# Projection column tiles spread over other stages, output gates pipelined over ScalarE, and first operands loaded one stage ahead

## The edit

The tiles of `Side` are dealt out anew: convolution 7 to 6, delta-prompt 8 to 5, delta-sample 0 to 4, rotation 3 to 2, retention-prompt 0 to 1, retention-sample 0 to 3, gate B 3 to 0; the small projection keeps 2 and gate A 1. The gate stages take their sums of squares on ScalarE, one token tile at a time, with scaling and transposing following tile by tile; the gains are loaded at the start of the program. The first weight chunk of stream A, stream B and the branches is loaded at once in the stage ahead, into one tile kept for it; the conv state, the masks and the rotary table are loaded during a stream.

```diff
-SIDE_BESIDE = {"ba": 2, "cv": 7, "dp": 8, "gate_a": 1, "rope": 3, "gate_b": 3}
+SIDE_BESIDE = {"ba": 2, "cv": 6, "dp": 5, "ds": 4, "gate_a": 1, "rope": 2, "rp": 1, "rs": 3, "gate_b": 0}
...
+def load_early(sp, loads, sem):
+
+    for dst, src in loads:
+        sp.dma_start(dst, src).then_inc(sem, 16)
+    wait(sp, sem, 16 * len(loads))
...
@@ stream
-                            for n in range(PARTS):
+                            for n in range(PARTS if first_raw is None else 0):
                                 sp.dma_start(raw[0][:, part(n), :], job.w[:, part(n), 0:WCOLS]).then_inc(w_first[n], 16)
...
@@ Side.quarters
-        for _ in range(count):
+        for _ in range(min(count, 2 * self.halves - self.quarter)):
...
@@ small_projection
                 side.on_sync(sp)
+                load_early(sp, early, early_loaded)
...
@@ delta_sample
                 for n in range(0, NS, 2):
                     sp.dma_start(S[:, n:n + 2, :, :].rearrange("p b h v -> p (b h) v"),
                                  a["state_delta"][0, n:n + 2].rearrange("b h k v -> k (b h) v")).then_inc(loaded[n // 2], 16)
+                side.on_sync(sp)
                 for n in range(0, NS, 2):
                     sp.wait_ge(upd, n + 2)
...
                 pe.matmul(k.pb[0][:, 0:2 * BH], k.ones[0:NS, :], bgs[:, :, :, :].rearrange("p n b h -> p (n b h)"),
                           start=True, stop=True).then_inc(sums, 1)
+                side.quarters(pe, 2 * side.halves - NS - H)
                 for b in range(NS):
...
+                    side.quarters(pe, 1)
+                side.quarters(pe, H)
                 pe.wait_ge(upd, NS)
...
@@ gate_and_turn
-                sp.dma_start(g[:, :], gn.to_broadcast([P, width])).then_inc(loaded, 16)
+                load_early(sp, early, early_loaded)
                 side.on_sync(sp)
...
+                def scale(t, r):
+                    dve.wait_ge(rooted, t + 1)
+                    own.fence(dve.reciprocal(ss[0:r, t, :], ss[0:r, t, :]))
                     dve.wait_ge(gained, t + 1)
...
+                    for h in range(H):
+                        e = slice(h * width, (h + 1) * width)
+                        ins = dve.scalar_tensor_tensor(o_tok[0:r, t, e], o_tok[0:r, t, e], ss[0:r, t, h:h + 1],
+                                                       gate[0:r, t, e], ALU.mult, ALU.mult)
+                    ins.then_inc(ready, 1)
...
+                staggered(scale, lower)
...
+                def square(t, r):
+                    for h in range(H):
+                        ins = act.activation(sq[0:r, h, :], heads(o_tok, t, r)[:, h, :], ACT.Square, scale=width ** -0.5,
+                                             accum_out=ss[0:r, t, h:h + 1])
+                    fence(act, ins, squared, t + 1)
+                    act.activation(ss[0:r, t, :], ss[0:r, t, :], ACT.Sqrt, bias=k.eps[0:r, :]).then_inc(rooted, 1)
...
+                if side.halves:
+                    side.round(act, 0)
+                    side.round(act, 1)
+                act.wait_ge(cleared, 1)
+                square(0, ROWS[0])
+                square(1, ROWS[1])
+                for q in range(side.halves):
+                    side.take(act, q)
+                for t, r in enumerate(ROWS):
+                    upper(t, r)
+                    if t + 2 < NT:
+                        square(t + 2, ROWS[t + 2])
...
@@ retention_prompt
                              a["state_ret"][0].rearrange("b h k v -> k (b h) v")).then_inc(loaded, 16)
+                side.on_sync(sp)
                 sp.wait_ge(loaded, 16)
...
                     if t + 1 < NCH:
                         scores(t + 1)
+                    side.quarters(pe, side.halves // 2)
                     pe.wait_ge(a_done, t + 1)
...
@@ retention_sample
+                side.on_sync(sp)
                 for n in range(0, NS, 2):
                     sp.wait_ge(upd, n + 2)
...
+                    side.quarters(pe, 1)
+                side.quarters(pe, 2 * side.halves - NS)
                 pe.wait_ge(upd, NS)
```

More of the change, by code:

```diff
@@ L194, in load_constants @@
     k.ba_w = k.sb("ba_w", [P, DC, 2 * H])
+    k.gn_a, k.gn_b = k.sb("gn_a", [P, DK]), k.sb("gn_b", [P, DV_B])
     n = 2 * H * P + H + NS * NS
@@ L359, in stream @@
 @phase
-def stream(k, name, jobs, extra=()):
+def stream(k, name, jobs, extra=(), first_raw=None):
     nc = k.nc
@@ L367, in stream @@
     with ExitStack() as ctx:
-        raw = [k.sb(f"{name}_raw{b}", [P, DC, WCOLS], F32, ctx) for b in range(2)]
+        raw = [first_raw if b == 0 and first_raw is not None else k.sb(f"{name}_raw{b}", [P, DC, WCOLS], F32, ctx) for b in range(2)]
         whi = [k.sb(f"{name}_whi{b}", [P, DC, WCOLS], F32R, ctx) for b in range(2)]
@@ L457, in _ @@
                 for n in range(PARTS):
-                    act.wait_ge(w_first[n], 16)
+                    if first_raw is None:
+                        act.wait_ge(w_first[n], 16)
                     act.activation(whi[0][:, part(n), :], raw[0][:, part(n), :], ACT.Copy).then_inc(first_hi, 1)
@@ L549, in __init__ @@
         self.tiles = range(before, before + SIDE_BESIDE[name])
-        self.halves = 2 * SIDE_BESIDE[name]
+        self.halves, self.quarter = 2 * SIDE_BESIDE[name], 0
         self.k, (self.w, self.hi, self.lo, self.dram) = k, k.side_operands
@@ L553, in __init__ @@
         sb = lambda n, s, dt=F32: [k.sb(f"{name}_{n}{b}", s, dt, ctx) for b in two]
+        if not self.halves:
+            return
         self.raw, self.w_hi, self.w_lo = sb("w_raw", [P, DC, P]), sb("w_hi", [P, DC, P], F32R), sb("w_lo", [P, DC, P], F32R)
@@ L576, in on_sync @@
             sp.dma_start(self.dram[:, tile:tile + 1, :], self.result[n % 2][:, :, :]).then_inc(self.stored[n % 2], 16)
-        for b in range(2):
+        for b in range(2 if self.halves else 0):
             wait(sp, self.stored[b], 16 * ((len(self.tiles) + 1 - b) // 2))
@@ L633, in side_column, with first_chunk @@
     return COL_QK_B + tile * P if tile < 2 * H else COL_SEL_A + (tile - 2 * H) * P
+def first_chunk(w, c0):
+    return columns(w, c0, WCOLS)
 def columns(w, c0, n):
@@ L654, in small_projection @@
 @phase
-def small_projection(k, pre, hi, lo, beta, logd):
+def small_projection(k, pre, hi, lo, beta, logd, early):
     nc = k.nc
@@ L737, in convolve @@
 @phase
-def convolve(k, a, o, pre, k_tok, v_tok):
+def convolve(k, a, o, pre, k_tok, v_tok, st):
     nc = k.nc
@@ L795, in _ @@
             def _(pe):
-                pe.wait_ge(loaded, 16)
                 for c in range(CT):
@@ L898, in delta_prompt @@
 @phase
-def delta_prompt(k, a, o, pre, k_tok, v_tok, beta, logd):
+def delta_prompt(k, a, o, pre, k_tok, v_tok, beta, logd, masks):
     nc = k.nc
@@ L1163, in delta_sample @@
             ("own", "e_done", "spread", "sums", "ready", "kv", "upd", "dv", "omm", "stored", "taken"))
+        side = Side(k, "ds", ctx)
         ch = lambda c: pre[:, c:c + H, NP_TOK:T]
@@ L1175, in _ @@
                 sp.wait_ge(stored, 8 * NS)
+            @block.gpsimd
+            def _(pool):
+                side.on_gpsimd(pool)
             @block.scalar
@@ L1179, in _ @@
                 act.activation(eg[:, :], logd[0:NS, 4, :], ACT.Exp).then_inc(e_done, 1)
+                side.on_scalar(act)
             @block.vector
@@ L1234, in gate_and_turn @@
 @phase
-def gate_and_turn(k, a, name, o_tok, gate, gn, width, hi, lo):
+def gate_and_turn(k, a, name, o_tok, gate, gn, width, hi, lo, early=()):
     nc = k.nc
@@ L1240, in gate_and_turn @@
     with ExitStack() as ctx:
-        g = k.sb(name + "_gain", [P, width], F32, ctx)
-        sq = k.sb(name + "_sq", [P, W], F32, ctx)
+        sq = k.sb(name + "_sq", [P, H, width], F32, ctx)
         ss = k.sb(name + "_ss", [P, NT, H], F32, ctx)
-        loaded, gained, own_s, summed, rooted, ready, turned, hi_done, lo_done = (k.sem(name + "_" + n) for n in
-            ("loaded", "gained", "own", "summed", "rooted", "ready", "turned", "hi_done", "lo_done"))
+        early_loaded, gained, own_s, squared, rooted, ready, turned, hi_done, lo_done, cleared = (k.sem(name + "_" + n) for n in
+            ("early", "gained", "own", "squared", "rooted", "ready", "turned", "hi_done", "lo_done", "cleared"))
         heads = lambda x, t, r: x[0:r, t, :].rearrange("p (h e) -> p h e", h=H)
         side = Side(k, name, ctx)
+        ahead = side.halves // 2
         with nc.Block() as block:
@@ L1265, in _, with lower @@
                 own = Own(dve, own_s)
[L1266 to L1274, removed]
-                    dve.wait_ge(gained, t + 1)
-                    dve.tensor_tensor(o_tok[0:r, t, :], o_tok[0:r, t, :], gate[0:r, t, :], ALU.mult).then_inc(ready, 1)
-                q = 0
-                for t, r in enumerate(ROWS):
+                def scale(t, r):
+                    dve.wait_ge(rooted, t + 1)
+                    own.fence(dve.reciprocal(ss[0:r, t, :], ss[0:r, t, :]))
+                    dve.wait_ge(gained, t + 1)
+                    for h in range(H):
```

(65 more changed lines are left out.)

18 lines of the change are left out of this document (4 added, 14 removed).

## What the kernel has to compute

```
xn   = rmsnorm(x);  proj = xn @ w_in          # columns: qkv_a 1536, gate_a 512, b_a/a_a 8, q_b/k_b 1024,
                                              #          v_b 1024, gate_b 1024, sel_a 1024, sel_b 1024
A: causal conv + silu, l2norm(q, k), gated delta rule (4 heads, 128 x 128 state)
B: rotary on q, k, retention (4 heads, 128 x 256 state)
o_a  = rmsnorm(o_a) * gn_a * silu(gate_a);  o_b = rmsnorm(o_b) * gn_b * silu(gate_b)
m    = sigmoid(sel_a) * (o_a @ w_br_a) + sigmoid(sel_b) * (o_b @ w_br_b)
h    = x + m @ w_out
q    = rmsnorm(h) @ w_q; top 16 of 128 x 128 product keys for 8 heads; gate = softmax(best)
h    = h + sum_k gate_k * gelu(<hn, u[e_k]>) * v[e_k]
y    = rmsnorm(h)           # outputs: y, and the conv, delta and retention states
```

## Baseline

| | |
|---|---|
| median of three runs | 2611.62 us (2605.42 to 2616.17) |
| the profiled execution | 2608.37 us, span 2606.6 us |
| TensorE matmul busy | 1958.2 us, 75% of the span |
| VectorE busy | 1361.3 us, 52% |
| GpSimd busy | 1251.7 us, 48% |
| ScalarE busy | 577.5 us, 22% |
| mean granted TensorE clock | 0.927 |

### One profiled run, no edit

The page is one execution under the profiler, slowest core; times in us unless marked ns, Lnnn a source line. Parts: engine busy times, 40 slices in busy tenths (PEclk is TensorE's granted clock), DMA queues, the critical chain, the costliest instruction groups (busy, mean ns, idle before and its releaser), DMA issues.

```text
span 2606.6 us, 24977 instructions
## 1 busy us (share of the span) xinstructions
PE 1958.2 (75%) x8692; PEld 1204.3 (46%) x8692; DVE 1361.3 (52%) x2783; ACT 577.5 (22%) x1167; POOL 1251.7 (48%) x1083
## 2 busy tenths in 40 slices
PE   4988698779785986958776777766777667676778
PEld 3988697469644976843222222222223222222222
DVE  2144443531546424984566566656666666665541
ACT  4223122022102424222121121112212121211212
POOL 0011110010103002577777777777777777777774
PEclk8998799579877997979999999999998999999999
DMA  3321110231322323899999999999999999999997
GB/s 104 97 54 38 44 50 13 77 119 49 95 87 80 122 98 98 274 318 370 362 377 350 359 386 360 376 356 370 372 381 344 352 366 369 362 377 350 366 384 268
DMA packets 247130, 636.91 MB, mean 244 GB/s; under 512 B 21071, under 2 KB 106383, under 8 KB 246626
## 3 DMA queue, kind: packets, MB, share of 16 engines
q0 software_dynamic: 149760, 545.33, 56.0%
q1 hardware_dynamic: 97258, 90.18, 11.0%
HBM read 617.59 MB, written 17.93 MB: 244 GB/s over the span
## 4 chain that ended last, share of the span: by engine, by line
POOL 26%; DMA 12%; PE 9%; issue 9%; DVE 3%; another core or an unknown queue 1%; ACT 0%; POOLq 0%; DVEq 0%
POOL v_row L1661 13%; POOL ex_u_row L1656 13%; DMA v_row<-in_peer_v,ex_eidx 12%; PE ps L1712 7%; DVE ex_u_row L1870 2%; PE ps L535 1%; PE ps L536 0%; PE ps L537 0%; DVE ex_w_lo L1804 0%; PE ps L1699 0%; DMA ex_u_row<-in_peer_u,ex_eidx 0%; PE ps L1694 0%; ACT ex_w_hi L1739 0%; DVE ex_hot L1855 0%
## 5 line engine op out<-in xcount | busy, mean ns | idle before, releaser
L1712 PE MATMUL ps<-v_row,ex_spread 128*128 128x512 f32 (+1 forms) x2080 | 1033.0, 625 | 406.1 <-DMA v_row<-in_peer_v,ex_eidx 320.0
L1870 DVE CUSTOM_DVE_ANT_0 ex_u_row<-ex_u_row,x_ffn 128x1024 f32<-128x1024 f32 x512 | 626.1, 1228 | 536.1 <-DMA ex_u_row<-in_peer_u,ex_eidx 489.7
L1712 PEld LDWEIGHTS ps<-v_row,ex_spread 128*128 128x128 f32 (+1 forms) x2080 | 359.4, 190 | 1062.8 <-DMA v_row<-in_peer_v,ex_eidx 671.6
L1661 POOL DMA_INDIRECT v_row<-in_peer_v,ex_eidx x512 | 576.1, 1125 | 193.8 <-issue 125.5
L1656 POOL DMA_INDIRECT ex_u_row<-in_peer_u,ex_eidx x512 | 561.6, 1097 | 212.6 <-issue 149.9
L1756 ACT ACTIVATE ex_spread<-square,ret_tables 128x128 f32<-128x128 f32 (+1 forms) x520 | 185.2, 393 | 774.7 <-PE ps L1712 400.9
L328 POOL TENSOR_TENSOR x_ffn<-norm_xn,norm_gains_row 128x1024 f32<-128x1024 f32 (+1 forms) x5 | 14.0, 2807 | 179.9 <-ACT norm_xn L283 179.9
L584 POOL TENSOR_TENSOR dp_w_lo<-dp_w_raw,dp_w_hi 128x1024 fp32r<-128x1024 f32 x8 | 19.2, 2408 | 166.9 <-ACT dp_w_hi L610 166.9
L535 PE MATMUL ps<-proj_b_whi,x_lo 128*128 128x256 f32 (+1 forms) x320 | 90.7, 283 | 9.4 <-DVE proj_b_wlo L476 9.4
L584 POOL TENSOR_TENSOR cv_w_lo<-cv_w_raw,cv_w_hi 128x1024 fp32r<-128x1024 f32 x7 | 16.9, 2422 | 155.5 <-ACT cv_w_hi L610 155.5
L1750 ACT ACTIVATE ret_tables<-ret_tables 128x16 f32<-128x16 f32 (+1 forms) x33 | 7.1, 216 | 380.0 <-DVE ret_tables L1870 241.5
(11 more groups left out here) (394 smaller groups left out, 3604.3 us busy)
## 6 DMA issues: line engine op xcount, KB each, us to landing
wq_raw<-in_peer_wq SPq DMA_DIRECT2D x16, 512.0 KB
ex_u_row<-in_peer_u,ex_eidx POOLq DMA_INDIRECT x512
v_row<-in_peer_v,ex_eidx POOLq DMA_INDIRECT x512
proj_a_raw<-in_w_in SPq DMA_DIRECT2D x7, 1024.0 KB, 5.1
proj_b_raw<-in_w_in SPq DMA_DIRECT2D x7, 1024.0 KB, 5.3
dp_w_raw<-in_w_in SPq DMA_DIRECT2D x8, 512.0 KB
S_sample<-in_state_ret SPq DMA_DIRECT2D x1, 4096.0 KB
out_ret_s<-S_sample SPq DMA_DIRECT2D x4, 1024.0 KB, 4.5
```

Of the source, the lines that this page charges most:

```text
L1661: pool.indirect_dma_start(v_row[:, n % RING, :], None, a["peer_v"][0], bass.IndirectOffsetOnAxis(ap=index_of(n), axis=0)).then_inc(v_loade ...
L1712: ins = pe.matmul(k.pv[t % 2][0:r, c, :], spread[:, n % RING, 0:r], v_row[:, n % RING, c * 512:(c + 1) * 512], start=first, stop=last)
L1870: dve.tensor_tensor_reduce(u, u, x, 1.0, 0.0, ALU.mult, ALU.add, coef[:, n:n + 1]).then_inc(dotted, 1)
```

## Timing with the edit

Run time went up by 1.4%.

The changed kernel takes 2644.9 us (median of 10, 2634.09 to 2651.76) against 2607.93 us before (median of 10): a ratio of 1.0135 (95% interval 1.0111 to 1.0159), slower by some 35 us. The profiled execution took 2642.61 us, with a span of 2640.8 us against 2606.6 us.

What follows compares the result with a forecast made beforehand. Every stage ends at a barrier, so the prediction summed changes in stage lengths, TensorE's total work unchanged: -42.5 + 40.5 = -2 us, nothing measurable. It predicted 2610 us, range 2588 to 2631.

Steps and rivals of the forecast that it cites:

- retention-sample: Retention-sample stage: gains three column tiles, and its stores go behind them: +7 us.
- its staying at 0.50 there: Delta-sample loop, strongest way to slower: clock stays 0.50, each of eight pieces costs over 2 us, kernel about 2628 us.
- Retention-prompt: Retention-prompt stage: tile queued behind the 4 MB state, first piece near 725 us rather than 710: +16 us.
- Delta-sample: Delta-sample stage: tile queued behind 2 MB, four pieces ahead of the loop, which does not lengthen as clock rises: +14 us.
- Gate B: Output gate B stage: without its three tiles, estimated 25 us instead of 47.1 us: -22 us.
- The branches: Branch stage after gate B: first weights already on chip save TensorE about 5.5 of its 8.9 us wait.
- convolution: Convolution stage: loses one load wait and one tile's lower half on GpSimd (2.4 us): -4.5 us.
- delta-prompt: Delta-prompt stage: drops three tiles, about 0.6 us in each of 12 steps: -6 us.
- rotation: Rotation stage: loses one load wait and one tile's lower half on GpSimd, like the convolution: -4.5 us.
- gate A with its stream: Gate A and the stream after it: its tile now waits behind a 1 MB load: +2 us.
- the small projection: Small projection and its stream: +1.5 us.

## Review

### Why the prediction was wrong

- **The main cause.** The forecast was -2 us; the profiled span grew by 34.2 us. Of these 36 us, 25 lie in retention-sample, which, given three column tiles, grew from 49.6 to 81.5 us where +7 us had been forecast. For each sample its loop alternates products that contract over 8 rows with one piece (12 matmuls over 128 rows) of a column tile, and TensorE stayed at a granted clock of 0.50 (1.2 GHz) through it although it was busy 8.00 of every 8.00 us; a sample took 6.61 us instead of 3.41. With the 8-row products widened to 128 rows and nothing else in the loop altered, the clock was 1.00 (2.4 GHz), a sample took 3.15 us, the stage 57.2 us and the kernel 2614.7 us, 1.0040 times the kernel before instead of 1.0135. That stage is 7.6 us over the old one, close to the +7 of the forecast. This is no proof of the forecast's working, which gives no terms for the 7 us, but it is the size that the stage has at the full clock.
- **The step that failed** is the sentence that retention-sample gains three tiles, with its stores behind them, for +7 us. It says nothing of TensorE's clock in that loop. The forecast asked about the clock in the other sample loop only, delta-sample's, expected the added matmuls to lift it there, and named its staying at 0.50 there as the risk. In delta-sample it rose to 1.00 and a sample took 3.58 us instead of 4.0, as expected. What the forecast feared happened in the other loop, which had shown the same busy share and clock before the change (8.00 of 8.00 us at 0.50).
- **Not the amount of work.** With all twelve pieces moved behind that loop, the stage took 65.3 us instead of 81.5; with four of them moved from behind it to ahead of it, 62.1 us, the clock staying at 1.00 through the unchanged loop at 3.53 us per sample. The pieces and products are the same, in another order, and the clock at which most of them ran differs.
- **Retention-prompt was +21.0 us, not +16.** The mechanism was right, the size short. The forecast had the tile's load wait behind the 4 MB state; TensorE waited 16.2 us for the tile's low half. The other 4.8 us, by subtraction, had no term in the sum; how they divide between the pieces, their copies and the clock (0.79 from 727 to 740 us) was not tried. With the tile's load issued ahead of the 4 MB state, the wait was 5.9 us, the stage 44.0 us instead of 55.8, and the kernel took 2630.7 us (1.0086 times the kernel before).
- **Delta-sample was +17.4 us, not +14.** The forecast had its tile wait behind the 2 MB state, with four pieces ahead of the loop. Along the timeline, that wait and the four pieces delayed VectorE's first operation on a result by 13.8 us (23.7 us into the stage instead of 9.9), the loop, with the clock at 1.00, gave 2.2 us back, and the end of the stage, with pieces still to do and the state's stores behind the tiles' stores, took 5.8 us more. But with the four pieces moved behind the loop that delay was gone and the stage was still 66.7 us instead of 68.8. So the wait ahead of the loop is not what the four tiles cost here: without it the stage ends nearly as late.
- **Gate B gave 19.4 us, not 22.** Most of it is the three tiles leaving: with the tiles in their old places the pipelined gate took 45.0 us, against 27.7 us without them and 47.1 us before. The first four scaling operations took 8.63 us on VectorE while GpSimd multiplied the gains, against 1.67 us for later ones. The Trainium skill (SBUF — State Buffer, section "SBUF: two separate sides") calls the port pair that VectorE and GpSimd share an exclusive lock, held for a whole instruction; these durations agree with it. Whether this is the missing 2.6 us was not tried; in the kernel before, VectorE's multiplications in gate B were slowed beside GpSimd too (3.39 us, and 1.21 us once GpSimd had ended).
- **The branches gave 2.1 us, not 5.5.** The forecast's own term came out: TensorE's wait for the first weights fell from 8.9 to 3.4 us. But its waits for the later chunks of weights, which the sum left out, rose from 4.1 to 6.2 us.
- **What was right:** convolution (-3.8), delta-prompt (-7.2), rotation (-5.2), gate A with its stream (+1.2) and the small projection (+0.6) all came within 1.2 us of the forecast. For delta-prompt the forecast's own working, 0.6 us in each of 12 steps, gives 7.2 us, of which its sum counted 6. With the tiles in their old places and the rest of the change kept, the kernel took 2599.8 us, a ratio of 0.9981 (0.9962 to 1.0000): the pipelined gates and early loads cost nothing, and by the ratios the new places cost about 40 us.

### What to carry to other kernels

Before filler work goes into a loop, read the granted clock of that loop itself, in every loop that gets some. Here one piece per sample made a sample 0.4 us shorter in the loop that was lifted to 1.00 (delta-sample) and 3.2 us longer in the one that stayed at 0.50 (retention-sample). In the latter, four pieces just ahead of the loop, or wider products in it, gave the full clock. And when a small load that an engine needs early shares a queue with a large one that is needed late, issue the small one first: that alone took retention-prompt from 55.8 to 44.0 us.

### What the hardware showed that was not expected

- Retention-sample's loop, with TensorE busy all the time, kept whichever clock it was entered at: the same instructions ran at 0.50 (6.61 us per sample) when entered at 0.50, and at 1.00 (3.53 us per sample) when four pieces ran ahead. The Trainium skill (TensorE: Matmul & The Clock Gate, section "What's actually happening") says that "the default state is throttled, and activity releases the throttle", by how busy the engine has recently been. The run of pieces agrees with that; a loop that the trace shows busy 8.00 of 8.00 us at 0.50 does not, if busy is read as in the profile, and the measurement decides.
- How many rows the products contract made the difference in that loop: with 128 rows in place of 8, entered at 0.50, it went to 1.00 by itself (6.61 us per sample became 3.15). In delta-sample, where half of the columns of the loop's own products are contracted over 128 rows, the clock rose to 1.00 with one piece per sample and none ahead; that the rows are the reason there too is argued, not shown.
- Four 128x256 operations of VectorE took 8.63 us while GpSimd worked on the gains, and 1.67 us once it had ended.

The first two groups of gate B's scaling on VectorE's timeline, and GpSimd's timeline beside them, both of the kernel after:

```profile
850.17 8.63 DVE L1291 SCALAR_TENSOR_TENSOR v_b<-v_b,gate_b_ss,gate_b 128x256 f32<-128x256 f32 x4
858.73 0.17 DVE L1287 RECIPROCAL gate_b_ss<-gate_b_ss 128x4 f32<-128x4 f32 x1
858.93 1.67 DVE L1291 SCALAR_TENSOR_TENSOR v_b<-v_b,gate_b_ss,gate_b 128x256 f32<-128x256 f32 x4
```

```profile
846.45 12.07 POOL L1276 TENSOR_TENSOR gate_b<-gate_b,gn_b 128x1024 f32<-128x1024 f32 x5 [47.25 <-POOLq L170]
```

GpSimd's group ends at 858.52 us, and VectorE's operations take their short time from 858.93 us on.
